# The choosing of a unit's experts cut into seven pieces, and the comparisons of both key halves in one operation

## The diff under test

`top16` is split into `first8` and `next8`. The four pieces of a unit's choosing become seven: pieces 0 and 1 as before, piece 2 the sums and their first eight, piece 3 the next eight, piece 4 the splitting of the positions and the comparisons, piece 5 the products and the sums over them, piece 6 the expert numbers and the gates. One piece stands behind each of batches 1 to 7; around the middle of the units (n of 14 and 15) several stand behind one batch. The comparisons, products and sums of the two key halves are each one operation over 128x512 instead of two over 128x256; their buffer begins where the 256 sums lie, which are no longer needed then. ScalarE's exponential follows piece 3, and its signal is given behind the next eight.

```diff
--- before.py
+++ after.py
@@ -224,7 +224,7 @@
         self.sc = at(c + 512, NA, 256)
         c += 1024
         self.cand = at(c, TOPK, TOPK)
-        self.hot = at(c + 256, TOPK, TOPK)
+        self.hot = at(c, 2, TOPK, TOPK)
         self.cand2 = at(c + 512, 256)
         self.s2 = at(c + 768, P)
         c += 896
@@ -1587,13 +1587,17 @@
     return NA * (n // (UNITS // 2)) + n % NA
 
 
+PIECES = 7
+
+
 def pieces(n, b):
 
     if n == TURNOVER:
         return [(n + 2, 0)] if b == BATCHES - 1 else []
     if n == TURNOVER + 1:
-        return [(n + 1, b + 1)] if b < 3 else [(n + 2, b - 4)] if b > 3 else []
-    return [(n + AHEAD, b // 2)] if b % 2 == 1 and n + AHEAD < UNITS else []
+        unit, at = (n + 1, b + 1) if b < 3 else (n + 2, b - 4)
+        return [(unit, piece) for piece in {0: (0,), 1: (1,), 2: (2, 3), 3: (4, 5, 6)}.get(at, ())]
+    return [(n + AHEAD, b - 1)] if b > 0 and n + AHEAD < UNITS else []
 
 
 def settles(n, b):
@@ -2297,7 +2301,7 @@
                     if b == 6 and query_of(n) is not None:
                         key_scores(query_of(n))
                     for unit, piece in pieces(n, b):
-                        if piece == 2:
+                        if piece == 3:
                             gates(unit)
                     if f is not None and b == 4:
                         square(f)
@@ -2314,11 +2318,14 @@
 
                 dve.drain()
 
-            def top16(val, ind, src, rest):
+            def first8(val, ind, src, rest):
 
                 settle(dve.max(val[:, 0:8], src))
                 dve.max_index(ind[:, 0:8], val[:, 0:8], src)
                 settle(dve.match_replace(rest, val[:, 0:8], src, LOWEST))
+
+            def next8(val, ind, rest):
+
                 settle(dve.max(val[:, 8:16], rest))
                 last = dve.max_index(ind[:, 8:16], val[:, 8:16], rest)
                 settle(last)
@@ -2330,7 +2337,9 @@
                 if piece == 0:
                     dve.wait_ge(S["sc"], v + 1)
                 if piece < 2:
-                    last = top16(m.tv[:, piece, :], m.ti[:, piece, :], m.sc[:, t, P * piece:P * (piece + 1)], m.s2)
+                    val, ind = m.tv[:, piece, :], m.ti[:, piece, :]
+                    first8(val, ind, m.sc[:, t, P * piece:P * (piece + 1)], m.s2)
+                    last = next8(val, ind, m.s2)
                     if piece == 1:
                         last.then_inc(S["taken"], 1)
                 elif piece == 2:
@@ -2339,16 +2348,19 @@
                     if n > 0:
                         dve.wait_ge(S["gexp"], n)
                         dve.wait_ge(S["quad_ps"], n)
-                    top16(m.cv, m.ci, both(m.cand), m.cand2)
-                    dve.tensor_scalar(m.small[:, 0:1], m.cv[:, 0:1], -1.0, None, ALU.mult).then_inc(S["top"], 1)
+                    first8(m.cv, m.ci, both(m.cand), m.cand2)
+                elif piece == 3:
+                    dve.tensor_scalar(m.small[:, 0:1], m.cv[:, 0:1], -1.0, None, ALU.mult)
+                    next8(m.cv, m.ci, m.cand2).then_inc(S["top"], 1)
+                elif piece == 4:
+                    dve.tensor_scalar(m.ch[:, 0, :], m.ci, 4, None, ALU.logical_shift_right)
+                    settle(dve.tensor_scalar(m.ch[:, 1, :], m.ci, 15, None, ALU.bitwise_and))
+                    settle(dve.tensor_tensor(m.hot, spread(m.ch, 3, TOPK), spread(spread(m.iota, 1, TOPK), 1, 2),
+                                             ALU.is_equal))
+                elif piece == 5:
+                    settle(dve.tensor_tensor(m.hot, m.hot, spread(m.ti, 2, TOPK), ALU.mult))
+                    settle(dve.tensor_reduce(m.i12, m.hot, AX, ALU.add))
                 else:
-                    settle(dve.tensor_scalar(m.ch[:, 0, :], m.ci, 4, None, ALU.logical_shift_right))
-                    settle(dve.tensor_scalar(m.ch[:, 1, :], m.ci, 15, None, ALU.bitwise_and))
-                    for a in range(2):
-                        settle(dve.tensor_tensor(m.hot, spread(m.ch[:, a, :], 2, TOPK), spread(m.iota, 1, TOPK),
-                                                 ALU.is_equal))
-                        settle(dve.tensor_tensor(m.hot, m.hot, spread(m.ti[:, a, :], 1, TOPK), ALU.mult))
-                        settle(dve.tensor_reduce(m.i12[:, a, :], m.hot, AX, ALU.add))
                     dve.scalar_tensor_tensor(m.pick[:, 0, :], m.i12[:, 0, :], float(NKEYS), m.i12[:, 1, :], ALU.mult,
                                              ALU.add)
                     dve.wait_ge(S["gexp"], n + 1)
@@ -2500,7 +2512,7 @@
                     late_residual(i, "m_mo_ps", "m_x2")
 
             for n in range(AHEAD):
-                for piece in range(4):
+                for piece in range(PIECES):
                     choose(n, piece)
                 settled(n)
             for n in range(UNITS):
```

## The computation

```python
def peer(h, w_pq, sub_keys, expert_u, expert_v):
    ...
    q = (t @ w_pq).reshape(T, PEER_HEADS, 2, PEER_HALF)
    s = jnp.einsum('thpd,hpkd->thpk', q, sub_keys).astype(jnp.float32)
    sv, si = lax.top_k(s, PEER_TOPK)                                # 16 of 128, for each key half
    cand = sv[:, :, 0, :, None] + sv[:, :, 1, None, :]
    cv, ci = lax.top_k(cand.reshape(T, PEER_HEADS, PEER_TOPK * PEER_TOPK), PEER_TOPK)   # 16 of 256 sums
    i1 = jnp.take_along_axis(si[:, :, 0], ci // PEER_TOPK, axis=-1)
    i2 = jnp.take_along_axis(si[:, :, 1], ci % PEER_TOPK, axis=-1)
    idx = i1 * N_KEYS + i2
    gates = jax.nn.softmax(cv, axis=-1)
    ...
        u = expert_u[ib]
        hid = jax.nn.gelu(jnp.einsum('td,thkd->thk', tb, u).astype(jnp.float32), approximate=False) * gb
        return jnp.einsum('thk,thkd->td', hid.astype(tb.dtype), expert_v[ib])
```

## Baseline

| | |
|---|---|
| median of three runs | 1962.14 us (1959.97 to 1967.96) |
| profiled execution, time | 1961.38 us |
| profiled execution, span | 1959.6 us |
| TensorE busy | 1414.3 us (72%) |
| VectorE busy | 1268.2 us (65%) |
| GpSimd busy | 862.0 us (44%) |
| ScalarE busy | 593.3 us (30%) |
| VectorE idle before L2517, waiting for gathers | 278.0 us |
| mean DMA rate over the span | 324 GB/s |

### Profiler output for the unedited kernel

The page is one execution under the profiler, slowest core; times in us unless marked ns, Lnnn a source line. Parts: engine busy times, 40 slices in busy tenths (PEclk is TensorE's granted clock), DMA queues, the critical chain, the costliest instruction groups (busy, mean ns, idle before and its releaser), DMA issues.

```text
span 1959.6 us, 20955 instructions
## 1 busy us (share of the span) xinstructions
PE 1414.3 (72%) x7172; PEld 748.3 (38%) x7172; DVE 1268.2 (65%) x2762; ACT 593.3 (30%) x1417; POOL 862.0 (44%) x653
## 2 busy tenths in 40 slices
PE   6998858777758878787887875666666666666564
PEld 5775758566524444332444322212222121221111
DVE  2333874413388899866768675777776777777764
ACT  5345323432223333222334232233222222222212
POOL 4321623152155555543444443544454555455542
PEclk9999979889879999888998987987888888787767
DMA  5111450161599999999999999999999999999996
GB/s 215 65 65 43 151 182 2 36 215 67 166 405 409 383 418 411 412 402 421 420 421 395 410 392 376 421 421 421 416 406 420 414 421 405 416 414 412 418 421 265
DMA packets 101194, 635.52 MB, mean 324 GB/s; under 512 B 10944, under 2 KB 18880, under 8 KB 29024
## 3 DMA queue, kind: packets, MB, share of 16 engines
q0 software_dynamic: 73728, 536.90, 66.9%
q1 hardware_dynamic: 27360, 97.28, 13.7%
HBM read 619.33 MB, written 10.62 MB: 321 GB/s over the span
## 4 chain that ended last, share of the span: by engine, by line
DMA 30%; DVE 16%; PE 15%; POOL 4%; issue 4%; ACT 2%; DVEq 1%; POOLq 0%; ACTq 0%
DMA arena<-experts,arena 30%; PE ps L1888 10%; DVE arena L2517 8%; POOL arena L1814 4%; DVEq L2315 1%; PE ps L1843 1%; ACT arena L2289 1%; DVE arena L2374 1%; PE ps L1903 1%; DVE arena L2348 1%; DVE arena L2350 1%; DVE arena L2351 1%; DVE arena L2320 1%; DVE arena L2406 0%; DVE arena L2322 0%
## 5 line engine op out<-in xcount | busy, mean ns | idle before, releaser
L1814 POOL DMA_INDIRECT arena<-experts,arena x512 | 602.7, 1177 | 739.3 <-PE ps L1888 607.3
L1888 PE MATMUL ps<-arena 128*64 128x512 f32 x2048 | 634.6, 751 | 383.3 <-ACT arena L2289 320.2
L2517 DVE CUSTOM_DVE_ANT_0 arena<-arena 128x1024 f32<-128x1024 f32 x512 | 651.8, 1288 | 286.0 <-DMA arena<-experts,arena 278.0
L1888 PEld LDWEIGHTS ps<-arena 128*64 128x64 f32 x2048 | 148.0, 158 | 733.1 <-ACT arena L2289 516.4
L2282 ACT ACTIVATE arena<-arena 128x2 f32<-128x2 f32 x256 | 52.1, 203 | 832.3 <-DVE arena L2517 832.0
L1843 PE MATMUL ps<-arena 128*128 128x256 f32 x512 | 161.7, 433 | 4.9 <-PEq L303 4.9
L2289 ACT ACTIVATE arena<-arena 128x64 f32<-128x64 f32 x512 | 150.2, 340 | 8.4
L1843 PEld LDWEIGHTS ps<-arena 128*128 128x128 f32 x512 | 94.4, 207 | 107.1 <-issue 98.8
L370 POOL TENSOR_TENSOR w_lo<-slab,w_hi_mem 128x2048 fp32r<-128x2048 f32 x11 | 50.3, 4579 | 101.4 <-ACT w_hi_mem L361 101.4
L370 POOL TENSOR_TENSOR w_lo<-slab,w_hi_mix 128x2048 fp32r<-128x2048 f32 (+1 forms) x10 | 46.4, 4644 | 88.6 <-ACT w_hi_mix L361 88.5
L1826 POOL TENSOR_TENSOR arena<-arena 128x512 f32<-128x512 f32 x64 | 68.9, 1077 | 1.2
(11 more groups left out here) (385 smaller groups left out, 2183.3 us busy)
## 6 DMA issues: line engine op xcount, KB each, us to landing
arena<-w_pq SPq DMA_DIRECT2D x32, 512.0 KB, 8.1
slab<-w_in SPq DMA_DIRECT2D x9, 1024.0 KB, 4.9
arena<-experts,arena POOLq DMA_INDIRECT x512, 12.6
tile_spill<-arena SPq DMA_DIRECT2D x22, 256.0 KB, 3.6
slab<-w_mk SPq DMA_DIRECT2D x4, 1024.0 KB, 4.8
slab<-w_mv SPq DMA_DIRECT2D x4, 1024.0 KB, 4.7
slab<-w_out SPq DMA_DIRECT2D x4, 1024.0 KB, 4.8
slab<-w_mq SPq DMA_DIRECT2D x4, 1024.0 KB, 5.0
```

The costliest lines, as they stand in the source:

```text
L1814: pool.indirect_dma_start(m.ring[g % slots], None, dram["experts"], bass.IndirectOffsetOnAxis(ap=m.idx[n % 2][:, c:c + 1], axis=0)).then_i ...
L1888: last = pe.matmul(ps[W * j:W * (j + 1), ACC + half, :], m.spot[b % 2][:, i, :], m.ring[(TOPK * n + GATHERS * b + i) % slots][:, D + 512 * ...
L2517: last = dve.tensor_tensor_reduce(u, u, m.hrep[t][c % ROWS], 1.0, 0.0, ALU.mult, ALU.add, m.dot[n % 2][:, c:c + 1])
```

## Timing with the edit

Run time stayed within half a per cent, down by 0.33%.

The kernel after took 1955.83 us (median of 9 runs, 1952.06 to 1958.35), the kernel before 1961.81 us (9 runs beside them, 1958.86 to 1967.96). The ratio is 0.9967, with a 95% interval from 0.9954 to 0.998: the change saves 6.0 us by the medians, and the saving is clear of the noise. The profiled execution had a span of 1954.0 us, against 1959.6 us.

A forecast was written before the change was run, and what follows sets the result against it. The prediction took transfers, not VectorE, to bound the expert part; 0.7 us from the start plus about 2 us from sooner regrouping made some 3 us saved, hence 1959 us, range 1951 to 1965.

The forecast's parts named there:

- the transfers bound the kernel: Expert part, about 540 to 1940 us: transfers, not VectorE, set the time; DMA share 1.01 over 1300 to 1400 us.
- a unit costs VectorE 0.7 us less: Choosing of each unit: about 0.5 us less in operations and 0.2 us in gaps, 22 us over 32 units.
- the start brings 0.7 us, by an earlier first gather: First two units, chosen before the first product: the first gather starts 0.7 us earlier.
- the saved work turns into idle time in all thirty other units: Thirty units chosen behind a saturated transfer: VectorE's saving becomes more idle time before L2517, already waiting 205 us for gathers.
- one window of 100 us in the second half: 1300 to 1400 us: DMA share 1.01 at 418 GB/s, VectorE busy 71.6 us, read as transfers bounding the expert part.
- one dip at 648 to 660 us: 648 to 652 and 656 to 660 us, DMA shares 0.61 and 0.79: transfers starve, 2.4 us lost.
- the placing helps by letting TensorE regroup sooner, 1 to 2 us: Where transfers starve: spread pieces let TensorE regroup and free slots sooner, 1 to 2 us at most.
- The slower outcome that the prediction named: Work behind seven batches, not four, frees slots late: half a microsecond per unit, 1978 us; chance of slower 0.03.

## Review

### Why the time fell, and what the prediction had right and wrong

**The main cause.** The change saves time because VectorE does less in every unit: the comparisons, products and sums of both key halves in three operations of 128x512 instead of six of 128x256. With these wide operations alone, and the pieces left at their four old places, the kernel took 1954.2 us against 1962.7 us (ratio 0.9948, 0.9929 to 0.9967); with the seven pieces alone and the narrow operations it took 1960.7 us (0.9985). The whole change gave 1955.8 us against 1961.8 us. The small edits that came with the change (the moved buffer, the later signal to ScalarE) are in all three kernels, and so cannot be what sets the wide operations apart.

**That the transfers bound the kernel: right in the main.** The mean DMA share stays at 1.00 to 1.01 from 560 us on, and the saved work shows as longer waits of VectorE for gathers (291 us against 278 us over the span).

**That a unit costs VectorE 0.7 us less: close.** The chain from the splitting of the positions to the gates, in the first unit, of the kernel before and after (start, us):

```profile
535.38 0.17 DVE L2345 TENSOR_SCALAR arena<-arena 128x16 uint32<-128x16 uint32 x1
...
539.19 0.23 DVE L2356 TENSOR_SCALAR arena<-arena 128x16 f32<-128x16 f32 x1
```

```profile
535.10 0.17 DVE L2356 TENSOR_SCALAR arena<-arena 128x16 uint32<-128x16 uint32 x1
...
535.43 0.69 DVE L2358 TENSOR_TENSOR arena<-arena 128x512 f32<-128x512 uint32 x1
...
538.05 0.23 DVE L2368 TENSOR_SCALAR arena<-arena 128x16 f32<-128x16 f32 x1
```

From 4.04 us (the prediction had 4.2 us) to 3.18 us: 0.86 us. The wide operations give 0.70 us of it, as predicted; the rest is in the main the wait dropped between the two splittings of the positions. A wide operation takes 0.69 us, as estimated. With 0.43 us for 256 elements and 0.69 us for 512, about 0.17 us of each operation do not depend on its size (twice 0.43 less 0.69). The Trainium skill says the same in "VectorE: DVE Perf Modes", section "The TRN2 errata — SBUF-src ops pay a fixed extra latency per instruction": one large tile pays the fixed part once, many small ones each time; the trace agrees.

**That the start brings 0.7 us, by an earlier first gather: too small.** Both first units are chosen before the first product. From the first operation of choosing to the first product it is 24.06 us before (528.53 to 552.59) and 22.16 us after (528.24 to 550.40), 1.9 us. The four other kernels with wide operations at the start also have 22.1 to 22.2 us there, the two without have 23.7 and 23.9 us. Unit 0 is finished 1.6 us earlier in the kernel after, though that moment scatters by several us from one profiled execution to another. The term counted one unit of two.

**That the saved work turns into idle time in all thirty other units, but for 1 to 2 us of starved transfers: this is the step that was mis-sized.** Between the ends of units 0 and 31 the kernel after was 4.0 us faster than the kernel before (1347.9 us in place of 1351.9), and the kernel with the wide operations at the old places 8.4 us (1343.5). The term was read from one window of 100 us in the second half and from one dip at 648 to 660 us. Starved moments lay all through the stretch from 560 to 1120 us: 21 of its 280 windows of 2 us had a DMA share under 0.95 before. Units 1 to 12 took 552.2 us before and 545.5 us after, 6.7 us less; units 13 to 31 gave 2.6 us of it back.

That VectorE's work costs time in this stretch was shown by adding some: with the wide operations done twice for units 2 to 15 (32 us of work) the kernel went from a ratio of 0.9948 to the kernel before to one of 1.0026, some 15 us, and the stretch from 415 to 403 GB/s. Done twice for units 16 to 31 (37 us of work) it cost some 7 us by the medians, with 4 us on either side; by the ends of units 12 and 31 in one execution each it was 3 us. So even behind transfers that look saturated VectorE's work was not free here, only cheaper. It is not the only thing that helps the first stretch: with the seven pieces and the narrow operations VectorE had no less to do, and units 1 to 12 took 545.5 us as well, in one execution. Why that kernel lost most of this again behind unit 12 is open.

**That the placing helps by letting TensorE regroup sooner, 1 to 2 us: the size fits, the way does not.** The wait for the gates did vanish (47 us to 2 us), and with the seven pieces alone 2.0 us were gained. But 41 of the 47 us lay behind 1120 us, where nothing was gained, and with the wide operations the earlier gates brought nothing: with the pieces at the old places, where TensorE waited 19.5 us, the kernel was not slower than after, and with each of the four groups one batch earlier, where it waited 2.2 us, it took 1958.6 us. That the size fits is thus luck. Whether the placing takes something from the wide operations (1955.8 us with it, 1954.2 us without) is left open, as the intervals of the two overlap. In VectorE's busy time it does: 1268.2 us before, 1246.3 us with the wide operations alone, 1261.7 us with the whole change.

**The slower outcome that the prediction named (1978 us, if work behind seven batches let slots come free late) did not come.** A small trace of harm by the placing is there, of another kind. The wide comparison in its new place behind batch 5 sometimes meets GpSimd's product of the gates. The timeline of the kernel after, VectorE and GpSimd at 1437 us:

```profile
1437.50 2.19 DVE L2358 TENSOR_TENSOR arena<-arena 128x512 f32<-128x512 uint32 x1
...
1438.08 1.05 POOL L1830 TENSOR_TENSOR arena<-arena 128x512 f32<-128x512 f32 x1
```

2.19 us in place of 0.69 us; seven of the 32 comparisons do this, each ends 0.56 us after such a product of GpSimd, and together they cost VectorE 10.5 us. That is most of the 15 us by which its busy time exceeds that of the kernel with the wide operations at the old places, where no comparison is held. How much of this reaches the end of the kernel was not measured apart.

### What to carry to other kernels

Size a saving by the stretch where the bounding resource runs short, and look for such moments in fine windows (2 us here) over the whole stretch: under an average share of 1.00 there was room for 7 us, and the one dip that was counted stood for five. Where a change does two things, run each alone: the wait that vanished from the trace (47 us of TensorE) was worth little, as most of it lay where no time was gained, and the plainer half of the edit, fewer and larger operations, brought the gain. Adding a known amount of work in one stage, and then in another, gives a rough price of an engine's microsecond there, with an effect larger than the noise. What waits right behind the added work is in that price too. A moment read from one profiled execution, such as the end of a unit, is no match for medians: here these moments scattered by as much as the terms that were sought.

### What the runs showed of the hardware that had not been expected

A comparison on VectorE of two SBUF operands that by the profile had begun 0.6 us before a GpSimd operation was still held until 0.56 us after it (all seven times, 2.2 us in place of 0.69 us). The Trainium skill, "SBUF — State Buffer", section "SBUF: two separate sides", says that a VectorE operation with two SBUF inputs and a GpSimd operation that reads SBUF take a shared pair of ports as an exclusive lock, and that whichever starts first keeps it for the whole instruction. The exclusion agrees with this trace (2.2 us in place of 0.69 us); who came first does not by the starts recorded, but the recorded spans of GpSimd are rough.
